# Forming half of the low weight parts of the up groups by adding transfers

## What was changed

In three of the four up groups of a chunk (all but the first), tiles 1 and 3 get their low part in another way. ScalarE writes `hi` as before, and then a second pass writes `lo = -raw`, rounded to fp32r, which is `-hi`. GpSimd then issues a transfer that reads the 1 MB weight tile from HBM once more and adds it onto `lo`. TensorE waits for that transfer's own semaphore before it uses the tile. VectorE no longer subtracts for those tiles; a memset of one column takes the subtraction's place in its order and passes `lo_ready` on when the negated copy is done. The other groups and tiles are as before. There are 2 layers x 4 chunks x 3 groups = 24 such groups and 48 such transfers of 1 MB. The loop over the two pairs of up groups is unrolled in the programs of TensorE, ScalarE and VectorE.

```diff
+ADDED = (1, 3)
...
+            def add_tiles(m):
+
+                for ch in range(CHUNKS):
+                    for u in range(1, QUARTERS):
+                        c = D * ch + COLS * u
+                        for i, j in enumerate(ADDED):
+                            pool.wait_ge(neg_ready, 24 * m + 6 * ch + 2 * (u - 1) + i + 1)
+                            pool.dma_start(lo[:, j], w_1[m][:, KPT * j:KPT * (j + 1), c:c + COLS],
+                                           accum_op=ALU.add).then_inc(lo_added[j], 16)
...
-            def cols_group(g, par, acts, after=None):
+            def cols_group(g, par, acts, after=None, added=None):
 
                 for j in range(TILES):
                     pe.wait_ge(lo_ready, 4 * g + j + 1)
+                    if added is not None and j in ADDED:
+                        pe.wait_ge(lo_added[j], added)
                     for k in range(KPT):
...
-                    with pe.Fori(0, 2) as p:
-                        up_pair(m, L, 8 * ch + 2 * p + g0, 4 * ch + 2 * p + n0, 4 * ch + r0, False)
+                    for p in range(2):
+                        up_pair(m, L, 8 * ch + (2 * p + g0), 4 * ch + (2 * p + n0), 4 * ch + r0, p, ch)
...
-            def up_window(g, n, par, k, fk):
-
-                split_some(g + 1, 3)
+            def negate_hi(j):
+
+                act.activation(lo[:, j], raw[:, j], ACT.Copy, scale=-1.0).then_inc(neg_ready, 1)
+
+            def up_window(g, n, par, k, fk, added):
+
+                for j in range(3):
+                    split_hi(g + 1, j)
+                    if added and j in ADDED:
+                        negate_hi(j)
                 copy_halves(g, n, par, mlp_half)
                 split_hi(g + 1, 3)
+                if added:
+                    negate_hi(3)
                 for s in range(2):
                     act.wait_ge(squared, k + (s + 1))
...
-            def up_window(g, n, par, k, fk):
-                split_some(g + 1, 3)
+            def pass_added(j, n):
+
+                dve.wait_ge(neg_ready, n)
+                dve.memset(added_mark[:, j:j + 1], 0.0).then_inc(lo_ready, 1)
+
+            def up_window(g, n, par, k, fk, added=None):
+                for j in range(3):
+                    if added is not None and j in ADDED:
+                        pass_added(j, added + 1)
+                    else:
+                        split_lo(g + 1, j)
                 dve.wait_ge(lo_ready, 4 * g + 7)
...
-                split_lo(g + 1, 3)
+                if added is not None:
+                    pass_added(3, added + 2)
+                else:
+                    split_lo(g + 1, 3)
```

More of the change, by code:

```diff
@@ L118, in build @@
         minus_half = sb("minus_half", [P, 2])
+        added_mark = sb("added_mark", [P, TILES])
         row_max = sb("row_max", [P, 4])
@@ L191, in build @@
         w_used = sem("w_used")
+        neg_ready = sem("neg_ready")
+        lo_added = {j: sem(f"lo_added{j}") for j in ADDED}
         first_block_done = sem("first_block_done")
@@ L381, in _ @@
             load_gb(0, 1)
+            add_tiles(0)
             ln_powers(2)
@@ L428, in _ @@
             load_gb(1, 1)
+            add_tiles(1)
             ln_powers(4)
@@ L647, in _, with up_pair @@
             last_out_group(G_WO + 3, 3, F, 1)
-            def up_pair(m, L, g, n, r, first):
+            def up_pair(m, L, g, n, r, p, ch, first=False):
                 pe.wait_ge(res_added, 2 * r - 1)
@@ L657, in up_pair @@
                 else:
-                    cols_group(g, 0, X)
+                    cols_group(g, 0, X, added=48 * ch + (16 * (3 * CHUNKS * m) + 32) if p else None)
                 pe.wait_ge(res_added, 2 * r)
                 pe.wait_ge(halves_added, 2 * n)
-                cols_group(g + 1, 1, X)
+                cols_group(g + 1, 1, X, added=48 * ch + (16 * (3 * CHUNKS * m) + (48 if p else 16)))
             def down_first(m, ch, g, n, r):
@@ L668, in mlp @@
                 g0, n0, r0 = G_MLP[m], COLS_MLP[m], RES_MLP[m]
-                up_pair(m, L, g0, n0, r0, True)
-                up_pair(m, L, g0 + 2, n0 + 2, r0, False)
+                up_pair(m, L, g0, n0, r0, 0, 0, True)
+                up_pair(m, L, g0 + 2, n0 + 2, r0, 1, 0)
                 down_first(m, 0, g0 + 4, n0 + 4, r0)
@@ L682, in mlp @@
                 ch = CHUNKS - 1
-                with pe.Fori(0, 2) as p:
-                    up_pair(m, L, 2 * p + (g0 + 8 * ch), 2 * p + (n0 + 4 * ch), r0 + 4 * ch, False)
+                for p in range(2):
+                    up_pair(m, L, 2 * p + (g0 + 8 * ch), 2 * p + (n0 + 4 * ch), r0 + 4 * ch, p, ch)
                 down_first(m, ch, g0 + 8 * ch + 4, n0 + 4 * ch + 4, r0 + 4 * ch)
@@ L926, in mlp @@
                 with act.Fori(0, CHUNKS - 1) as ch:
-                    with act.Fori(0, 2) as p:
+                    for p in range(2):
                         for e in range(2):
-                            up_window(8 * ch + 2 * p + (g0 + e), 4 * ch + 2 * p + (n0 + e), e,
-                                      8 * ch + 4 * p + (32 * m + 2 * e), 8 * p + 4 * e)
+                            up_window(8 * ch + (2 * p + g0 + e), 4 * ch + (2 * p + n0 + e), e,
+                                      8 * ch + (4 * p + 32 * m + 2 * e), 8 * p + 4 * e, 2 * p + e < 3)
                     with act.Fori(0, 4) as q:
@@ L933, in mlp @@
                 ch = CHUNKS - 1
-                with act.Fori(0, 2) as p:
+                for p in range(2):
                     for e in range(2):
                         up_window(2 * p + (g0 + e + 8 * ch), 2 * p + (n0 + e + 4 * ch), e,
-                                  4 * p + (32 * m + 2 * e + 8 * ch), 8 * p + 4 * e)
+                                  4 * p + (32 * m + 2 * e + 8 * ch), 8 * p + 4 * e, 2 * p + e < 3)
                 with act.Fori(0, 3) as q:
@@ L1297, in mlp @@
                 with dve.Fori(0, CHUNKS - 1) as ch:
-                    with dve.Fori(0, 2) as p:
+                    for p in range(2):
                         for e in range(2):
-                            up_window(8 * ch + 2 * p + (g0 + e), 4 * ch + 2 * p + (n0 + e), e,
-                                      8 * ch + 4 * p + (32 * m + 2 * e), 8 * p + 4 * e)
+                            u = 2 * p + e
+                            up_window(8 * ch + (2 * p + g0 + e), 4 * ch + (2 * p + n0 + e), e,
+                                      8 * ch + (4 * p + 32 * m + 2 * e), 8 * p + 4 * e,
+                                      6 * ch + (24 * m + 2 * u) if u < 3 else None)
                     dve.wait_ge(res_scaled, 8 * (L + 1))
@@ L1306, in mlp @@
                 ch = CHUNKS - 1
-                with dve.Fori(0, 2) as p:
+                for p in range(2):
                     for e in range(2):
+                        u = 2 * p + e
                         up_window(2 * p + (g0 + e + 8 * ch), 2 * p + (n0 + e + 4 * ch), e,
-                                  4 * p + (32 * m + 2 * e + 8 * ch), 8 * p + 4 * e)
+                                  4 * p + (32 * m + 2 * e + 8 * ch), 8 * p + 4 * e,
+                                  6 * ch + 24 * m + 2 * u if u < 3 else None)
                 out_window(g0 + 8 * ch + 4, 0, r0 + 4 * ch, w0 + 4 * ch, True, True, True)
```

## The computation

```python
def squared_relu_mlp(x, w1, w2):
    return jnp.square(jax.nn.relu(x @ w1)) @ w2
...
for i in range(DEPTH):
    y = diff_attention(...) if i % 2 == 0 else gla(...)
    h = layer_norm(DN_ALPHA * h + y, ln_g[i, 0], ln_b[i, 0])
    f = squared_relu_mlp(h, mlp_w1[i], mlp_w2[i])
    h = layer_norm(DN_ALPHA * h + f, ln_g[i, 1], ln_b[i, 1])
```

## Baseline

| what | value |
|---|---|
| time, median of 2 runs | 2232.72 us |
| span of the profiled execution | 2231.0 us |
| TensorE (PE) busy | 2208.7 us, 99% |
| VectorE (DVE) busy | 1262.0 us, 57% |
| of it `lo = raw - hi`, 384 tiles | 882.0 us, mean 2303 ns |
| ScalarE (ACT) busy | 897.8 us, 40% |
| of it `hi` from `raw`, 384 tiles | 734.5 us, mean 1917 ns |
| GpSimd (POOL) busy | 108.5 us, 5% |
| hardware DMA queue (the weight loads) | 406.87 MB, 53.4% of 16 engines |
| software DMA queue (issued by GpSimd) | 9.25 MB, 1.1% of 16 engines |

### Profiler output for the unedited kernel

How to read it: one execution, slowest core, us unless ns; L and a number is a source line. 1 busy time by engine, 2 the same in 40 slices (tenths; PEclk the granted TensorE clock), 3 DMA queues, 4 the chain that set the end, 5 groups by cost and what they waited for, 6 DMA issues and landing times.

```text
span 2231.0 us, 28775 instructions
## 1 busy us (share of the span) xinstructions
PE 2208.7 (99%) x11312; PEld 1876.4 (84%) x11312; DVE 1262.0 (57%) x1074; ACT 897.8 (40%) x754; POOL 108.5 (5%) x94
## 2 busy tenths in 40 slices
PE   7999999999999999999999999999999999999998
PEld 6888888988888888888888888889888888888886
DVE  5555555854554464455676566668544645554555
ACT  4444443443343343343454344334434434433431
POOL 2000000300000000000020111102000000000000
PEclk9999999999999999999999999999999999999999
DMA  8545556654655554655446445647555546555542
GB/s 283 179 141 197 170 179 216 215 185 169 219 192 189 188 188 163 217 186 188 151 152 210 172 150 181 232 151 245 171 212 190 181 170 214 193 193 189 181 163 109
DMA packets 206592, 417.04 MB, mean 187 GB/s; under 512 B 6640, under 2 KB 6640, under 8 KB 205504
## 3 DMA queue, kind: packets, MB, share of 16 engines
q1 hardware_dynamic: 205056, 406.87, 53.4%
q0 software_dynamic: 1472, 9.25, 1.1%
HBM read 414.00 MB, written 2.10 MB: 187 GB/s over the span
## 4 chain that ended last, share of the span: by engine, by line
PE 98%; issue 0%; DMA 0%; DVE 0%; ACT 0%; POOLq 0%; POOL 0%; SPq 0%
PE ps L435 97%; PE ps L508 1%; DMA raw<-in_attn_w_qkv_dram 0%; PE ps L747 0%; PE ps L595 0%; DVE res L1233 0%; PE ps L576 0%; DVE res L1224 0%; ACT hi L782 0%; POOLq L89 0%; POOL ln_rstd L343 0%; SPq L291 0%; DVE ln_stats L1186 0%; DVE res L1060 0%; DVE ln_mean_var L1215 0%
## 5 line engine op out<-in xcount | busy, mean ns | idle before, releaser
L1040 DVE TENSOR_TENSOR lo<-raw,hi 128x2048 fp32r<-128x2048 f32 x384 | 882.0, 2303 | 582.9 <-ACT hi L782 582.8
L782 ACT ACTIVATE hi<-raw 128x2048 fp32r<-128x2048 f32 x384 | 734.5, 1917 | 929.4 <-PE ps L435 913.7
L435 PE MATMUL ps<-X,hi 128*128 128x512 f32 (+1 forms) x3008 | 994.3, 385 | 6.1 <-ACT hi L782 6.1
L435 PE MATMUL ps<-hi,F 128*128 128x512 f32 x2560 | 793.2, 390 | 0.0
L435 PE MATMUL ps<-X,lo 128*128 128x256 f32 x2816 | 769.5, 282 | 0.0
L435 PEld LDWEIGHTS ps<-X,hi 128*128 128x128 f32 x3008 | 553.4, 189 | 123.8 <-ACT hi L782 6.5
L435 PEld LDWEIGHTS ps<-hi,F 128*128 128x128 f32 x2560 | 480.5, 188 | 99.5
L435 PEld LDWEIGHTS ps<-X,lo 128*128 128x128 f32 x2816 | 530.1, 190 | 3.9
L435 PE MATMUL ps<-lo,F 128*128 128x512 f32 x1280 | 498.0, 389 | 0.0
L435 PEld LDWEIGHTS ps<-lo,F 128*128 128x128 f32 x1280 | 240.3, 188 | 49.5
L435 PE MATMUL ps<-hi,X 128*128 128x512 f32 x768 | 246.7, 396 | 0.0
(11 more groups left out here) (110 smaller groups left out, 528.0 us busy)
## 6 DMA issues: line engine op xcount, KB each, us to landing
raw<-in_mlp_w_dram SPq DMA_DIRECT2D x256, 1024.0 KB, 5.2
raw<-in_attn_w_qkv_dram SPq DMA_DIRECT2D x48, 1024.0 KB, 5.2
raw<-in_gla_w_in_dram SPq DMA_DIRECT2D x48, 1024.0 KB, 5.2
raw<-in_attn_w_o_dram SPq DMA_DIRECT2D x16, 1024.0 KB, 5.9
raw<-in_gla_w_o_dram SPq DMA_DIRECT2D x16, 1024.0 KB, 5.2
work<-in_ln_g_dram POOLq DMA_DIRECT2D x4, 1024.0 KB, 7.2
work<-in_ln_b_dram POOLq DMA_DIRECT2D x4, 1024.0 KB, 10.3
res<-in_x_dram SPq DMA_DIRECT2D x8, 256.0 KB, 11.1
```

The costliest lines, as they stand in the source:

```text
L435: return pe.matmul(o, w, m, start=start, stop=stop)
L782: act.activation(hi[:, j], raw[:, j], ACT.Copy).then_inc(hi_ready, 1)
L1040: dve.tensor_tensor(lo[:, j], raw[:, j], hi[:, j].bitcast(F32), ALU.subtract).then_inc(lo_ready, 1)
```

## Timing with the edit

New time over old: 1.0206, so slower.

The change made the kernel slower: 2277.08 us (2273.70 to 2280.46, two runs) against 2232.72 us, a ratio of 1.0206 with a 95% interval of 1.0158 to 1.0255. That is 44.4 us. The range of the prediction (2228 to 2340) holds it; its likeliest case, no change at 2234 us, did not come. That the kernel is slower is clear; whether by more than 2% the interval leaves open.

A forecast was written before the change was run, and what follows sets the result against it. The prediction took TensorE as the bound, busy 2208.7 of 2231.0 us. Its terms summed to 0 us, perhaps a microsecond or two for instruction fetches, giving 2234 us, range 2228 to 2340.

The forecast's parts named there:

- likeliest case: Whole kernel: no change, 2234 us, all adding transfers landing within their tiles' slack; chance 0.60 of staying within 2%.
- No gain from unloading VectorE: VectorE: removing 48 subtractions, 110 us of its time, takes nothing off the path that sets the end.
- The slack of the tiles: Up groups: after ScalarE's two passes, the adding transfer has about 13.1 us for tile 1, 12.1 us for tile 3.
- The landing time: Adding transfers: each lands in about 10.3 us, like two GpSimd loads issued together, fitting 12.1 us by under 2 us.
- The slow case: Adds cost about four plain loads, landing after 17 us; 24 groups wait 5 us each, 2353 us; over 2% slower: 0.38.

## Afterwards

### Why the prediction was right in its range and wrong in its likeliest case

The main cause of the measured 44 us: the transfer that adds a 1 MB weight tile onto its negated high part lands 12.6 us after its issue, and TensorE comes to tile 3 about 11.8 us after that issue. TensorE therefore stops in every one of the 24 up groups that use such tiles, 42.4 us in all (15.5 us of it in the first such group of each MLP). About 5 of the 12.6 us pass before the transfer moves, because a 1 MB weight load is issued at the same moment and goes first. With ScalarE's negated copy put ahead of the high part, so that the transfers are issued about 1.8 us earlier and ahead of that load while they move the same bytes, 26 of the 28 waits vanished and the kernel took 2245.8 us. With plain transfers in their place it took 2242.1 us. The range held because it was drawn wide enough for a second case, in which every group waits; the time lies between the two cases.

*No gain from unloading VectorE: right.* The prediction said that TensorE is busy 99% of the span and waits for a weight split only once, so 110 us less on VectorE buys nothing. VectorE lost 102.6 us of work, and even with the waits for the transfers nearly gone, with plain transfers in their place, the kernel took 2242.1 us and not less than before.

*The slack of the tiles: right for tile 3, wrong for the first group.* The prediction gave tile 3 about 12.1 us, from the spacing of ScalarE's starts. Measured from the issue it was 11.8 us; GpSimd's hand-over takes 0.3 us. But the 13.1 us for tile 1 do not hold in the first up group with adds of each MLP. The group before it is worked in two passes by row blocks, and frees its tiles only in the second pass; tile 1 has 8.8 us there. The rows that the prediction used come from a later group. The waits there were 6.6 and 5.9 us, and they stayed when the other two transfers ahead in GpSimd's queue were moved away (7.3 and 6.5 us). The short slack is one part of them; the other is that these two transfers landed after 15.3 and 14.7 us, with three weight loads under way beside the first of them.

*The landing time: the step that failed.* The prediction priced an adding transfer like two loads from GpSimd issued together, 10.3 us, and concluded that it fits into 12.1 us "by under 2 us". It measured 12.6 us. The size was not far off for an add with less beside it: beside weight loads cut to a quarter, adds landed in 9.4 to 10.9 us (the first of each MLP left out). What was missing is the weight load that is issued together with the add and moves ahead of it: about 2.5 us between a full load and a thin one. A margin of under 2 us, made of two numbers that were each good to a microsecond or two, was read as "no change", and it should have been read as even odds.

*The slow case: right in kind, too large in size.* It foresaw four plain loads, a landing after 17 us and 24 waits of 5 us. There were 24 late groups, but most waited about one microsecond.

*What was not foreseen at all: TensorE's own work took 6 us longer, in part at a lower clock.* After a long stop TensorE comes back at a lower clock. The stop of 6.6 us and what followed, in the stretches 425 to 431, 431.2 to 437.7, 437.8 to 442 and 442 to 446 us (stretch, length, busy us of PE, PEld, DVE, ACT, POOL, granted clock, DMA share, GB/s):

```profile
425.00:431.00 6.00, 6.00 (x37) 5.16 (x35) 4.74 (x5) 1.09 (x2) 0.00 (x0) 1.00 1.04 315
431.20:437.70 6.50, 0.00 (x0) 0.00 (x0) 0.00 (x0) 3.10 (x2) 0.00 (x0) 0.72 1.08 295
437.80:442.00 4.20, 4.20 (x16) 3.68 (x17) 2.00 (x4) 3.47 (x4) 1.30 (x1) 0.63 1.05 399
442.00:446.00 4.00, 4.00 (x25) 3.51 (x24) 1.64 (x1) 0.95 (x1) 0.00 (x0) 1.00 1.09 306
```

The clock is full before, 0.63 on average over the 4.2 us after the stop (mostly the lower of the two levels, 1.2 GHz), and full again after that; only 16 matmuls pass there against 25 in the next 4 us. The Trainium skill, "TensorE: Matmul & The Clock Gate", Part 1, describes a gate that sets the clock by how busy TensorE has been; the trace agrees at this stop, full at 6.00 of 6.00 us busy and lower after 6.5 us of nothing. It is not the whole of it: in the kernel before, the clock also stood at 0.50 once, from 1145.0 to 1151.7 us, after TensorE was recorded busy in all of the 4.9 us ahead, much of that with matmuls of 16 rows. The stop of 0.97 us did not do this: it left the matmul behind it at 0.36 us, against 0.55 us after the long one. One of 2.51 us, at 1628.5 us, was followed by a clock of 0.50 from 1632.2 us on. How much of the 6.0 us is the clock is an estimate: TensorE worked 14.2 us at the lower level in the kernel after and 6.8 us in the one before, and half of that difference is 3.7 us. What makes the rest was not traced. So an adding transfer that is late by much costs more than its wait.

### What to carry to other kernels

Work taken off an engine that nobody waits for buys no time, and what replaces it can sit closer to the deadline than the work it replaced; here a 2.3 us subtraction became a 12.6 us transfer with 11.8 us to land in. When a new latency and its slack differ by less than the error of either, measure the slack at its worst place (here the first group of a loop, not a middle one) and price the transfer in the traffic that it will meet. If a transfer must stay, make what it waits for before the work that it does not need, and issue it ahead of the loads that the same event releases: swapping two ScalarE passes did both and recovered 31 of 44 us.

### What the runs showed of the hardware

When a 1 MB add from GpSimd began to move depended on what was issued beside it: about 5 us after its issue with a 1 MB weight load issued at the same moment, 2.4 us with one of 256 KB, 2.1 us when the 1 MB load came 1.8 us after it. The issue itself kept GpSimd 1.29 us for an add against 0.74 us for the plain form of the same shape. The plain form, also issued together with weight loads, landed in 8.8 us (7.8 at the least). The Trainium skill, "DMA: Bandwidth & Descriptors", Anatomy of one DMA, fits a transfer from GpSimd by 2.0 us plus the bytes over 436 GB/s, which is an estimate of 4.4 us for 1 MB. The nearest here is a norm's gain of 1 MB, issued at 326.4 us in the kernel before, with 4.8 us; the plain copies took about twice the estimate, and there the measurement decides.

The crowding goes both ways. In the kernel after, in the 3 us from 625.5 us on, an add moved 292 packets and the weight loads 4, although one had been issued at 624.81 us; it landed after 9.0 us. The median landing of the MLP's weight loads rose from 5.2 to 6.2 us. TensorE did not pay for that: its waits for a weight split were one of 6.1 us before and one of 4.5 us after.
